# Two attentions: the scores of the unit two ahead, issued between the two heads' transposes of the next unit

**Profile.** How to read it: one execution, slowest core, us unless ns; L and a number is a source line. 1 busy time by engine, 2 the same in 40 slices (tenths; PEclk the granted TensorE clock), 3 DMA queues, 4 the chain that set the end, 5 groups by cost and what they waited for, 6 DMA issues and landing times.

```text
span 1624.6 us, 20873 instructions
## 1 busy us (share of the span) xinstructions
PE 1594.9 (98%) x7970; PEld 1263.0 (78%) x7970; DVE 991.7 (61%) x1412; ACT 626.4 (39%) x1224; POOL 646.4 (40%) x419
## 2 busy tenths in 40 slices
PE   8999999999999999999999999999899999999997
PEld 6888667677888666788888888888668888888886
DVE  6997255567836688746555664457854665556444
ACT  4222334534634776443222222244654222222323
POOL 3444311054422332244444444444344444444443
PEclk9999999999999999999999999999999999999998
DMA  7222201042321000023232323223002332323221
GB/s 273 91 97 98 78 15 51 14 188 91 104 66 65 14 2 2 1 91 104 92 103 91 104 91 117 91 91 102 29 1 91 104 104 91 102 93 101 95 96 60
DMA packets 37811, 133.80 MB, mean 82 GB/s; under 512 B 4752, under 2 KB 5200, under 8 KB 37200
## 3 DMA queue, kind: packets, MB, share of 16 engines
q1 hardware_dynamic: 35552, 125.19, 22.6%
q10 hardware_dynamic: 2160, 7.28, 1.2%
HBM read 130.35 MB, written 2.10 MB: 82 GB/s over the span
## 4 chain that ended last, share of the span: by engine, by line
PE 89%; issue 4%; DVE 3%; ACT 2%; POOL 1%; DMA 0%; DVEq 0%; SPq 0%; ACTq 0%; POOLq 0%
PE ps L1632 18%; PE ps L1634 18%; PE ps L1633 18%; PE ps L2104 5%; PE ps L2103 4%; PE ps L2102 4%; PE ps L2046 3%; PE ps L2012 3%; PE ps L2027 3%; PE ps L1733 1%; ACT sb_arena L742 1%; PE ps L1763 1%; PE ps L2017 1%; PE ps L1785 1%; POOL sb_w_lo L440 1%
## 5 line engine op out<-in xcount | busy, mean ns | idle before, releaser
L440 POOL TENSOR_TENSOR sb_w_lo<-sb_raw,sb_w_hi 128x1024 fp32r<-128x1024 f32 x226 | 556.5, 2463 | 804.9 <-ACT sb_w_hi L472 761.4
L1632 PE MATMUL ps<-sb_x_hi,sb_w_hi 128*128 128x512 f32 x1320 | 517.9, 392 | 1.8 <-POOL sb_w_lo L440 1.1
L1634 PE MATMUL ps<-sb_x_hi,sb_w_lo 128*128 128x512 f32 x1320 | 513.9, 389 | 0.0
L1633 PE MATMUL ps<-sb_x_lo,sb_w_hi 128*128 128x512 f32 x1320 | 513.6, 389 | 0.0
L472 ACT CAST sb_w_hi<-sb_raw 128x1024 fp32r<-128x1024 f32 x226 | 237.7, 1052 | 639.5 <-PE ps L1634 451.1
L1632 PEld LDWEIGHTS ps<-sb_x_hi,sb_w_hi 128*128 128x128 f32 x1320 | 247.8, 188 | 55.9 <-issue 5.4
L1633 PEld LDWEIGHTS ps<-sb_x_lo,sb_w_hi 128*128 128x128 f32 x1320 | 247.8, 188 | 52.3 <-issue 1.4
L1634 PEld LDWEIGHTS ps<-sb_x_hi,sb_w_lo 128*128 128x128 f32 x1320 | 247.7, 188 | 52.1
L1461 DVE TENSOR_TENSOR sb_x_lo<-sb_arena,sb_x_hi 128x512 fp32r<-128x512 f32 x44 | 98.4, 2243 | 104.4 <-ACT sb_x_hi L803 104.4
L2104 PE MATMUL ps<-sb_x_hi,sb_w_lo 128*128 128x512 f32 x336 | 130.7, 389 | 0.0
L2102 PE MATMUL ps<-sb_x_hi,sb_w_hi 128*128 128x512 f32 x336 | 130.7, 389 | 0.0
(11 more groups left out here) (319 smaller groups left out, 1925.8 us busy)
## 6 DMA issues: line engine op xcount, KB each, us to landing
sb_raw<-in_w SPq DMA_DIRECT2D x227, 512.0 KB, 3.3
sb_arena<-in_cmp_w1k ACTq DMA_DIRECT2D x1, 2048.0 KB, 11.4
sb_arena<-in_cmp_w1v ACTq DMA_DIRECT2D x1, 2048.0 KB, 16.1
out<-sb_resid SPq DMA_DIRECT2D x6, 256.0 KB, 2.5
sb_resid<-in_x SPq DMA_DIRECT2D x4, 256.0 KB, 6.6
sb_resid<-in_x ACTq DMA_DIRECT2D x4, 256.0 KB, 7.1
sb_arena<-in_pool_w SPq DMA_DIRECT2D x1, 1024.0 KB, 12.0
sb_arena<-in_invc SPq DMA_DIRECT2D x1, 1024.0 KB, 14.0
```

Source lines behind the costliest of these rows:

```text
L440: nc.gpsimd.tensor_tensor(WL[:, w % SPL], raw[:, w % RAW], WH[:, w % SPL].bitcast(F32), ALU.subtract).then_inc(tile_split, 1)
L1632: mm(out, WH[:, s, k], XH[:, k], start=(k == 0), stop=False)
L1633: mm(out, WH[:, s, k], XL[:, k], start=False, stop=False)
L1634: ins = mm(out, WL[:, s, k], XH[:, k], start=False, stop=(k == KT - 1))
```

**Starting point.**

| what | value |
| --- | --- |
| time, median of 3 runs | 1627.41 us (1627.35 to 1628.55) |
| the profiled execution's own time | 1626.4 us |
| its span in the trace | 1624.6 us |
| granted TensorE clock, mean | 0.996 of full speed |
| TensorE busy | 1594.9 us (98%) |
| VectorE, ScalarE, GpSimd busy | 991.7, 626.4, 646.4 us |
| TensorE idle ahead of the transposes L2027 | 8.3 us, of which 5.9 us ended by ScalarE's copy L754 |

**Reference program.**

```python
def masked_softmax(s, mask):
    s = jnp.where(mask, s, -jnp.inf)
    m = jnp.max(s, axis=-1, keepdims=True)
    m = jnp.where(jnp.isfinite(m), m, 0.0)
    p = jnp.exp(s - m)
    d = jnp.sum(p, axis=-1, keepdims=True)
    return p / jnp.where(d > 0.0, d, 1.0)
...
        s = jnp.einsum('bgrqd,bgkd->bgrqk', q_blk, kb).astype(jnp.float32) * scale
        if sinks is None:
            p = masked_softmax(s, mask)
        else:
            s = jnp.where(mask, s, -jnp.inf)
            sink = sinks.astype(jnp.float32)[None, :, :, None, None]
            m = jnp.maximum(jnp.max(s, axis=-1, keepdims=True), sink)
            p = jnp.exp(s - m)
            p = p / (jnp.sum(p, axis=-1, keepdims=True) + jnp.exp(sink - m))
        return jnp.einsum('bgrqk,bgkd->bgrqd', p.astype(vb.dtype), vb)
```

**Modification.** The transposes of a unit can be asked for one head alone. In a step, TensorE now does the first head's transposes of the next unit, then the scores of the unit two ahead, then the second head's transposes of the next unit. The other engines' programs are the same.

```diff
-                def turn(v):
+                def turn(v, heads=range(2)):
                     c, pairs, m, i = units[v - v0]
-                    for hh in range(2):
+                    for hh in heads:
                         pe.wait_ge(p_exp, 2 * v + hh + 1)
                         if v >= 1:
                             pe.wait_ge(pt_a if hh else pt_d, v)
...
                 for v in range(v0, last):
+                    if v + 1 < last:
+                        turn(v + 1, [0])
                     if v + 2 < last:
                         score(v + 2)
                     if v + 2 == last and not swa:
                         pe.wait_ge(p_exp, 2 * (last - 1))
                         merged_part(stage, 0, range(MERGED_PARTS[stage][0]))
                     if v + 1 < last:
-                        turn(v + 1)
+                        turn(v + 1, [1])
                     if last_tile and v < v0 + 2:
                         pe.wait_ge(freed, T0["swa"] + 9 + v - v0)
                     output(v)
```

**Effect.** The edit cost 2.6% of the run time.

The kernel became slower: 1670.26 us (median of 5 runs, 1668.52 to 1670.97) against 1627.41 us; the ratio is 1.0265, with a 95% interval of 1.0254 to 1.0276, so about 43 us. The profiled execution's span is 1666.7 us against 1624.6 us, 42.1 us more. The instructions are the same in number (20873) and the mean granted clock is 0.997 of full speed, against 0.996.

What follows compares the result with a forecast made beforehand. TensorE was taken to set the pace in both attentions while softmax runs behind other matmuls. Losses of 18 us (first) and 14 us (second) gave 1627.4 + 32, rounded to 1658 us, range 1641 to 1669.

Steps and rivals of the forecast that it cites:

- a closed loop of one unit: Both attentions: next scores wait for the first head's transposes, which need the last unit's exponentials and VectorE's copy after both maxima.
- no gain from the gaps: Both attentions: rival that scores fill the second head's waits for ScalarE's copy (5.9 us), giving 1621.5 us; chance faster 0.05.
- which wait closes the loop: VectorE's copy ending at 605.56 in the first attention; the exponentials, 4.55 us after the scores, in the second.
- the size per unit in the first attention: Three-tile units: 2.67 us plus half of 0.64 us of transposes, 2.99 against 2.64, about 0.35 us more; some 18 us.
- a semaphore's delay: First attention: an estimated allowance in the loop, raising the increase per unit from about 0.35 us to 0.4.
- one unit taken for all: First attention: the three-tile unit's increase, 0.4 us with the delay, taken for the 46 units inside the loop, some 18 us.
- 1.0 us for each of 14 units: Second attention: 4.55 us to the sums' read plus four transposes makes 4.98 against 3.94 us; 14 us over 14 units.
- the forecast's own sum of 1659.4: Whole kernel: 1627.4 + 32 us, rounded to 1658 because the first units' waits on queries may hide a little.

**Why the direction was right and the time too low.**

**The main cause.** The change made a closed loop of one unit in both attentions. Before, TensorE asked for the exponentials of a unit only after the scores of the next one, so VectorE and ScalarE had a whole unit of TensorE's work to answer in. With the first head's transposes ahead of the scores, the next scores can't start before the last ones have come back as maxima, copy and the first head's exponentials. TensorE's idle time ahead of the transposes rose from 8.3 to 43.1 us. Three-tile units went from 2.64 to 3.26 us and two-tile units of the second attention from 3.94 to 5.18 us. Moving one half of the transposes behind the output instead, with the heads still apart, brought the time back to 1633.98 us, 0.5% above the kernel before; that shows that the wait and not the split cost most of the 43 us.

**Right: no gain from the gaps.** The forecast gave 0.05 to the case that scores would fill the gaps in which the second head's transposes wait for ScalarE's copy (5.9 us before). Those gaps did shrink, to 0.8 us, but 42 us of other waits ahead of the transposes stand against them: 24.3 us ended by ScalarE's exponentials (1.7 us before) and 17.5 us by VectorE's copy.

**Right in the main: which wait closes the loop.** The forecast said VectorE's copy in the first attention, because it stands behind both maxima, and the exponentials in the second. With VectorE's copy moved ahead of the maxima, three-tile units fell from 3.26 to 3.03 us and the kernel to 1658.49 us, while the second attention's units stayed at 5.18 us. Only in the one-tile units at the start of the first attention did the exponentials close the loop, which the forecast didn't separate (3.9 us of waits). One shortening isn't a cure here: in a three-tile unit the exponentials are ready only 606.45 - 606.17 = 0.28 us ahead of the transposes, so they close the loop next.

**Wrong: the size per unit in the first attention.** This is the step that failed. The forecast put the loop at 2.67 + 0.32 = 2.99 us against 2.64, 0.35 us more or 0.4 with a semaphore's delay, and took that for 46 units: 18 us. Measured were 0.61 us in three-tile units and 30.0 us in all. The first part of the loop, from the scores to the end of the copy, came out as forecast (2.66 against 2.67 us). Two terms behind it were missing or too small. From the copy's end to the first weight load of the transposes pass 0.12 us (606.33 to 606.45); the forecast's 0.05 us for a semaphore's delay was a guess that no row stood behind. The kernel before had a row for it in the second attention, where transposes waited for ScalarE's copy, which ended at 1191.23 + 0.59 = 1191.82, also 0.12 us ahead of the weight load:

```profile
1191.23 0.59 ACT L754 COPY sb_arena<-ps 128x512 f32<-128x512 f32 x1
1191.94 0.42 PEld L2027 LDWEIGHTS ps<-sb_ident,sb_arena 128*128 128x128 f32 x4 [0.44 <-issue]
1191.97 0.63 PE L2027 MATMUL ps<-sb_ident,sb_arena 128*128 128x128 f32 x4 [0.23 <-ACT sb_arena L754]
```

The transposes also hold up the next scores by 0.48 us and not 0.32 (606.45 to 606.93): 0.31 us of weight loads and a gap of 0.17 us ahead of the scores' weights. The same gap stood ahead of the scores in the kernel before, as one of the figures in the bracket of its row, but was counted there as part of the 2.64 us and left out when the loop was added up. 2.66 + 0.12 + 0.48 = 3.26 us.

The Trainium skill, page "TensorEngine Tiling (Array Packing)", section "Key Properties", says that changing the tiling mode drains TensorE. The trace agrees in that a gap of 0.17 us in the weight loads stands wherever TensorE goes from 128x128 transposes to the 64-row matmuls of the scores in the changed kernel, and one more change of shape per unit lengthened units by 0.15 us where the second half of the transposes stood behind the output.

**Wrong: one unit taken for all.** 0.4 us was carried from three-tile units to the others. Four-tile units, 16 of the 48, lost 3.97 - 3.29 = 0.68 us. Scores, maxima (1.29 us for both heads against 1.02), copy (0.68 against 0.55 us) and transposes of such a unit all take longer, which makes its loop 0.71 us longer than that of a three-tile unit, while its period before was only 0.65 us longer. Two-tile units lost 4.09 - 3.49 = 0.60 us. This error is small: 0.07 us more in 16 units is about 1 of the missing 12 us.

**Right in sum, wrong in build: the second attention.** Forecast were 1.0 us for each of 14 units, 14 us; measured were 12 to 14 us, but as 1.24 us in each of the last two-tile units and much less in the first ones (4 us in all over the first eight steps). That the sums agree is luck. The loop of a late unit was too short by the same two terms as above: from the read of the sums to the transposes pass 0.05 us, and the transposes hold up the next scores by 0.58 us (1223.32 to 1223.90) and not 0.43, so 5.18 us instead of 4.98. On the other side, the early units were slow already in the kernel before: one step there took 7.32 us, with a small VectorE operation behind a maximum (L1380) of 1.79 us where most others take 0.16. VectorE also works on the queries in these steps, which probably held them up; that is not shown, as no run took that work away.

**The range.** The likeliest case was set at 1658 us, below the forecast's own sum of 1659.4, and the range ended at 1669, 1.3 us below the result. The missing 12 us are the first attention's: 30 instead of 18, most of it the two terms above, 0.12 and 0.17 us per unit, for which the forecast had allowed 0.05 us.

**What to carry to other kernels.**

In a software pipeline, moving a consumer ahead of the next producer on the in-order engine can close a loop: write down the loop's whole round trip, with every copy that an in-order engine puts behind another operation, and compare it with the period, before asking which gaps the moved work might fill. Add the loop from start to start, with the gaps in the brackets and the delay from one engine's end to another's start: here the 0.12 and 0.17 us that were left out made 0.61 us of a term of 0.35. Splitting a block of work around work of another shape can cost TensorE time at the new seam even where nothing waits: here 0.15 us per unit.

**What the runs showed of the hardware that was not expected.**

- A change between the 128x128 transposes and the 64-row or 64-column matmuls leaves a gap in the weight loads, with no wait in it: 0.17 us in a three-tile unit in either direction, and 0.39 us from the outputs of two head pairs (matmuls of 256 columns) to transposes. One more change per unit, with the second half of the transposes behind the output, made units 0.15 us longer (2.79 against 2.64 us, 3.44 against 3.29 us).
- From the end of VectorE's copy to the transposes that it releases pass 0.12 us, as much as behind ScalarE's copy in the kernel before (1191.82 to 1191.94); from the end of ScalarE's read of the sums only 0.05 us (604.05 to 604.10, with VectorE's copy ahead of the maxima).
